# The halo's two tokens in the first MLP: output product with the weights stationary, summed in a tile of their own

### Which function is being tuned?

```python
def sqrelu_mlp(h, w_up, w_down):
    a = jax.nn.relu(h @ w_up)
    return (a * a) @ w_down

for i in range(DEPTH):                      # DEPTH = 2
    h = rmsnorm(x, norm_mix[i])
    if i % 2 == 0:
        dx, new_pool = pool_mixer(h, ...)   # trailing-window means, 15 tokens back
    else:
        dx, new_conv = conv_mixer(h, ...)   # gated depthwise conv, 2 tokens back
    x = x + dx
    x = x + sqrelu_mlp(rmsnorm(x, norm_mlp[i]), w_up[i], w_down[i])
return rmsnorm(x, norm_final), new_pool, new_conv
```

### Which lines change?

For the halo the two `down` steps of each chunk become one step, `down_halo`. Its operands change places: 128 x 128 blocks of `w_down` are stationary, and the two halo columns of `aT` move. Eight blocks of output channels with four matmuls each make 32 matmuls of two columns, all into one bank as 128 partitions x 16 columns. DVE adds this to a new tile `halo_T` (the first chunk copies). After the last chunk of the first MLP a new step `halo_sum` turns `halo_T` back by eight fp32 transposes into two banks, and DVE adds these to the halo's rows of `X`. `down_halo` and `halo_sum` count no slot in `background`.

```diff
 def second_half(it):
     kind = "down" if CHUNKS[ITS[it][0]][0] == "mlp" else "cout"
-    return [(kind, it, t, dh) for t in tiles_of(it) for dh in range(2)]
+    steps = [(kind, it, t, dh) for t in GRP[ITS[it][1]] for dh in range(2)]
+    return steps + ([("down_halo", it)] if HALO in tiles_of(it) else [])
...
         if step[0] in ("up", "down", "cin", "cout"):
             background()
+        if step[0] == "down_halo" and CHUNKS[ITS[step[1]][0]] == ("mlp", 0, 7):
+            seq.append(("halo_sum",))
...
+    halo_T = sb("halo_T", [128, 16], F32)
...
+        elif s[0] == "halo_sum":
+            added[HALO] = due("dv", s, 2)
...
+            elif kind == "down_halo":
+                it = s[1]
+                ci, g = ITS[it]
+                e.wait_ge(dve_ps, due("dv", ("up", it, 3)))
+                e.wait_ge(pool_w, due("w", ("piece", ci, 7)))
+                wait_bank(kp)
+                for d in range(8):
+                    for fb in range(4):
+                        mm = e.matmul(bank(kp)[:, 2 * d:2 * d + 2],
+                                      w_down_of(ci % 2)[:, fb, d * 128:(d + 1) * 128],
+                                      aT[it % 2][:, fb, 256:258], start=fb == 0, stop=fb == 3)
+                mm.then_inc(pe_ps, 1)
+            elif kind == "halo_sum":
+                e.wait_ge(in_conv, 32)
+                e.wait_ge(dve_ps, due("dv", halos[-1]))
+                for half in range(2):
+                    wait_bank(kp + half)
+                    for d4 in range(4):
+                        d = 4 * half + d4
+                        mm = e.transpose(out=bank(kp + half)[0:2, d4 * 128:(d4 + 1) * 128],
+                                         in_=halo_T[:, 2 * d:2 * d + 2], identity=identf)
+                    mm.then_inc(pe_ps, 1)
...
+            elif kind == "down_halo":
+                e.wait_ge(pe_ps, kp + 1)
+                if s == halos[0]:
+                    e.tensor_copy(out=halo_T, in_=bank(kp)[:, 0:16]).then_inc(dve_ps, 1)
+                else:
+                    e.wait_ge(dve_ps, due("dv", halos[halos.index(s) - 1]))
+                    e.tensor_tensor(out=halo_T, in0=bank(kp)[:, 0:16], in1=halo_T, op=ALU.add).then_inc(dve_ps, 1)
+            elif kind == "halo_sum":
+                for dh in range(2):
+                    e.wait_ge(pe_ps, kp + dh + 1)
+                    x = X[0:2, HALO, dh * 512:(dh + 1) * 512]
+                    e.tensor_tensor(out=x, in0=bank(kp + dh)[0:2, :], in1=x, op=ALU.add).then_inc(dve_ps, 1)
```

More of the change, by code:

```diff
@@ L257, in fills @@
         return "DA"
-    if kind in ("pool_mix", "conv_state_out"):
+    if kind in ("pool_mix", "conv_state_out", "halo_sum"):
         return "DD"
-    if kind in ("turn", "up", "down", "cout", "conv_state_in"):
+    if kind in ("turn", "up", "down", "down_halo", "cout", "conv_state_in"):
         return "D"
@@ L429, in build_program @@
     in_stage = [sem(f"in_stage{s}") for s in range(2)]
+    halos = [s for s in seq if s[0] == "down_halo"]
     in_first = [sem(f"in_first{k}") for k in range(8)]
@@ L454, in build_program @@
             last_turn[s[3]] = due("pe", s)
-        if s[0] in ("up", "cin", "down", "cout"):
+        if s[0] in ("up", "cin", "down", "down_halo", "cout"):
             ci = ITS[s[1]][0]
```

### What did one profiled run look like?

How to read it: one execution, slowest core, us unless ns; L and a number is a source line. 1 busy time by engine, 2 the same in 40 slices (tenths; PEclk the granted TensorE clock), 3 DMA queues, 4 the chain that set the end, 5 groups by cost and what they waited for, 6 DMA issues and landing times.

```text
span 1390.5 us, 24611 instructions; the slowest of 8 cores (1384.4 to 1390.5 us)
## 1 busy us (share of the span) xinstructions
PE 1337.8 (96%) x7344; PEld 682.0 (49%) x7344; DVE 873.9 (63%) x1424; ACT 392.2 (28%) x881; POOL 299.9 (22%) x369
## 2 busy tenths in 40 slices
PE   3799999999999999999999999999999999999997
PEld 2555554444444444454545454544444444444464
DVE  5576765555555555667777776755555555555576
ACT  5454421111111111453222234511111111111155
POOL 2421123021110202343304022511112020201033
PEclk9899999999999999999999999999999999999999
DMA  9630035031312312212303021203122130302024
GB/s 296 208 103 2 7 107 170 1 122 31 91 60 63 89 33 77 63 46 77 96 27 122 1 68 55 93 32 120 50 73 87 36 122 1 122 18 74 1 107 167
DMA packets 30140, 108.40 MB, mean 78 GB/s; under 512 B 3849, under 2 KB 4105, under 8 KB 29890
## 3 DMA queue, kind: packets, MB, share of 16 engines
q1 hardware_dynamic: 27378, 97.27, 22.0%
q10 hardware_dynamic: 2640, 9.57, 2.2%
HBM read 97.04 MB, written 9.79 MB: 77 GB/s over the span
## 4 chain that ended last, share of the span: by engine, by line
PE 92%; ACT 2%; DVE 2%; issue 1%; DMA 1%; POOL 1%; ACTq 0%; DVEq 0%; POOLq 0%
PE ps L610 36%; PE ps L598 36%; PE ps L624 12%; PE ps L635 4%; PE ps L586 2%; ACT junk L662 1%; DMA X<-xin 1%; PE ps L573 1%; POOL hb L899 0%; DVE X L832 0%; POOL W L933 0%; ACT sd L665 0%; DVE hT L815 0%; PE ps L552 0%; DVE yb L854 0%
## 5 line engine op out<-in xcount | busy, mean ns | idle before, releaser
L610 PE MATMUL ps<-W,aT 128*128 128x512 bf16 x2368 | 571.1, 380 | 0.9 <-DVE aT L825 0.5
L598 PE MATMUL ps<-hT,W 128*128 128x512 bf16 (+2 forms) x2816 | 559.3, 341 | 8.3 <-DVE hT L815 7.7
L832 DVE TENSOR_TENSOR X<-ps,X 128x512 f32<-128x512 f32 (+1 forms) x736 | 480.2, 683 | 11.3 <-PE ps L610 10.9
L825 DVE TENSOR_TENSOR aT<-ps,r 128x512 bf16<-128x512 f32 (+2 forms) x352 | 209.1, 594 | 400.8 <-ACT r L709 395.8
L709 ACT ACTIVATE r<-ps 128x512 f32<-128x512 f32 (+2 forms) x352 | 182.2, 520 | 776.5 <-PE ps L598 743.2
L598 PEld LDWEIGHTS ps<-hT,W 128*128 128x128 bf16 x2816 | 272.9, 98 | 257.2 <-issue 13.4
L610 PEld LDWEIGHTS ps<-W,aT 128*128 128x128 bf16 x2368 | 227.6, 97 | 254.8 <-issue 6.6
L624 PE MATMUL ps<-hT,W 128*128 128x512 bf16 (+2 forms) x960 | 196.4, 360 | 2.4 <-DVE gT L862 2.4
L933 POOL TENSOR_SCALAR W<-stage,gcolsb 128x512 bf16<-128x512 f32 x120 | 82.6, 704 | 507.8 <-PE ps L598 415.6
L624 PEld LDWEIGHTS ps<-hT,W 128*128 128x128 bf16 x960 | 93.1, 98 | 100.3 <-issue 8.3
L899 POOL TENSOR_SCALAR hb<-X,rs 128x1024 bf16<-128x1024 f32 (+1 forms) x56 | 65.5, 1170 | 253.2 <-ACT rs L669 226.5
(11 more groups left out here) (58 smaller groups left out, 392.4 us busy)
## 6 DMA issues: line engine op xcount, KB each, us to landing
stage<-wst SPq DMA_DIRECT2D x152, 512.0 KB, 4.3
X<-xin ACTq DMA_DIRECT2D x18, 512.0 KB, 7.1
y<-yo SPq DMA_DIRECT2D x18, 512.0 KB, 2.7
X<-wst SPq DMA_DIRECT2D x8, 512.0 KB, 22.3
wpf<-w_pool SPq DMA_DIRECT2D x1, 1024.0 KB, 10.5
psbb<-psb SPq DMA_DIRECT2D x1, 512.0 KB, 12.9
gb0b<-gb SPq DMA_DIRECT2D x1, 512.0 KB, 25.0
gfinb<-gfin SPq DMA_DIRECT2D x1, 512.0 KB, 5.5
```

The costliest lines, as they stand in the source:

```text
L598: mm = e.matmul(bank(kp)[:, 0:n], w_up_of(ci % 2)[:, d, fb * 128:(fb + 1) * 128], hT[:, d, c0:c0 + n], start=d == 0, stop=d == 7)
L610: mm = e.matmul(bank(kp)[0:R, :], aT[it % 2][:, fb, off:off + R], w_down_of(ci % 2)[:, fb, dh * 512:(dh + 1) * 512], start=fb == 0, stop=f ...
L825: e.tensor_tensor(out=aT[it % 2][:, fb, 0:n], in0=bank(kp)[:, 0:n], in1=r_sb[kr % 2][:, 0:n], op=ALU.mult).then_inc(dve_ps, 1)
L832: e.tensor_tensor(out=x, in0=bank(kp)[0:R, :], in1=x, op=ALU.add).then_inc(dve_ps, 1)
```

### How fast was the old version?

| | us |
|---|---|
| median of 3 runs | 1551.33 |
| lowest and highest of them | 1390.16, 1651.61 |
| the profiled execution | 1392.05 |
| its span on the slowest core | 1390.5 |
| spans of all cores | 1384.4 to 1390.5 |
| PE busy | 1337.8 (96%) |
| DVE busy | 873.9 (63%) |
| ACT busy | 392.2 (28%) |
| POOL busy | 299.9 (22%) |

### What happened to the run time?

The kernel needs nearly the same time, 0.44% less.

| | before, us | changed, us |
|---|---|---|
| median | 1391.07 (6 runs) | 1384.55 (6 runs) |
| lowest and highest | 1389.76, 1651.61 | 1382.57, 1386.06 |
| profiled execution | 1392.05 | 1386.06 |
| its span, slowest core | 1390.5 | 1384.5 |
| ratio | | 0.9956, 95% interval 0.9941 to 0.9971 |

By the ratio the changed kernel is 0.44% or 6.1 us faster, 4.0 to 8.2 us by the interval; the two medians lie 6.5 us apart. The median of 1551.33 shown ahead came from three executions, two of which lay far above the rest of the six; the ratio leaves such disturbed ones out.

The account below looks back on a forecast made before the run. PE was taken to bound the first MLP, busy 350.00 of 350.00 us from 200 to 550 us. Span 1390.5 - 15.2 + 6.4 + 1.9 = 1383.6, with 1.55 around it 1385.1 us; range 1380 to 1396.

Parts of the forecast that it names:

- The sum: Whole kernel: span 1390.5 - 15.2 + 6.4 + 1.9 = 1383.6 us, 1385.1 us with the 1.55 us around it; chance 0.60.
- What goes: First MLP: the halo's old matmuls, 1.90 us a chunk (1.74 matmuls, 0.16 stationary shape change), 15.2 us for eight chunks.
- What comes: First MLP: 32 two-column matmuls with weight loads per chunk at 25 ns each, 0.80 us a chunk, 6.4 us for eight.
- The pairs at 41 ns: Rival for the new bursts: loads and matmuls alternate at 41 ns, 10.5 in place of 6.4, 1389.2 us; chance 0.13.
- the 66 ns of the fp32 transposes: Rival for the new bursts: instruction feed sets the pace, priced at 66 ns, 16.9 us, 1395.6 us in all; chance 0.09.
- the serial load of 97 or 107 ns: New bursts: full load shows each time, 24.8 us (1403.5 in all) or 27.3; chance 0.08 shared with serial additions.
- The sum over the same two columns: Rival in the bursts: additions to the same PSUM columns serialise, 34 us, 1412.7 us; chance 0.08 shared with serial loads.
- The sign that was named against the forecast: In the new bursts: matmul starts 40 ns or more apart would show the forecast wrong.
- The turn back: `halo_sum`, once at the first MLP's end: 0.87 us of transposes plus a 1.0 us wait, 1.87 us.
- The wait: PE ahead of `halo_sum` waits for DVE's last addition to `halo_T`: 1.0 us, 0.6 if prompt, 1.4 at worst.
- What was to cost nothing: First MLP: 8 us less DVE work, weight pieces up to three steps later; waits behind the first MLP move along.
- The range: Whole time: 1380 to 1396 us takes in all but the serial case; the likeliest case by itself spans 1381 to 1389.

### Why was the prediction right?

**The sum.** 1385.1 us was forecast and 1384.55 measured; in the stretch 15.2 - 6.4 - 1.9 = 6.9 us were forecast and 7.20 measured. The stretch is what bears the forecast out. That the whole time agrees within 0.6 us is in part luck, since it scatters by 3.5 us with the start-up part and the clock behind the stretch, and the forecast started from one execution that had a fall of the clock of its own.

**What goes.** 15.2 us were put down, 1.90 a chunk. Without the halo's product a chunk is 0.80 us shorter than in the changed kernel, and that one is 1.12 shorter than before: 1.92 a chunk, so 15.4 us. The split into 1.74 for the matmuls and 0.16 for the shape was right in kind; the kernel with the wide stationary gives the shape 0.20.

**What comes.** The choice of 25 ns, from a burst of eight whose blocks had 32 rows, held for 256 loads of 128 rows (median 25 ns, 29 at most). It was taken off a row of only eight matmuls, with an allowance of 0.09 us, so that it held to the nanosecond is more than that row could promise. The pairs at 41 ns, the 66 ns of the fp32 transposes and the serial load of 97 or 107 ns were bounds only. The sum over the same two columns every 25 ns doesn't serialise, which no row of before could show. The sign that was named against the forecast, starts 40 ns or more apart, did not come.

**The turn back.** 0.87 us for the transposes was exact, and two stationary columns in fp32 pay no change of shape: the up behind starts 109 ns after the last transpose, as each transpose after the one before it, and with the turn back later the first transpose starts 549.42 - 547.69 = 1.73 us after the up ahead of it, no more than an up takes. The wait was 0.91 where 1.0 was taken, since PE started 0.25 and not 0.3 behind DVE.

**What was to cost nothing.** DVE's relief was worth nothing where 6.4 of its 8.3 us were given back, and no wait of PE for weights came up. PE's waits within the first MLP, after the start-up part:

```profile
PE ps L641 <- DVE halo_T L864: 0.8, 1, 0.8
```

One step missed by a little: that the parts behind the first MLP keep their waits. On cores whose clock held, the time behind the stretch grew by about 0.5 us. Waits of PE on core 1 from 600 us on, before and after (us in total, times, longest):

```profile
PE ps L624 <- DVE gT L862: 2.4, 1, 2.4
```

```profile
PE ps L655 <- DVE gT L905: 2.7, 2, 2.4
```

A second wait for `gT` of about 0.3 us has opened in the convolution, about half of the 0.5. The order of the steps there is the same, and the kernel with DVE's work given back has `halo_sum` too but not this wait (2.4 us, once). Why it opened was not tried.

**The range.** 1380 to 1396 held every run of the changed kernel (1382.57 to 1386.06). The forecast named no place where the clock could differ between cores, although has cores from 1384.4 to 1390.5 us. In the kernel before, cores 5 and 6 stood at 0.50 for 6.8 us near 850 us and the others didn't, which makes some 2.7 us of that spread, more than a third of the whole gain.

### What carries over to other kernels?

With a handful of tokens, make the weights stationary and let the tokens move: a matmul with its 128 x 128 bf16 load cost 25 ns for 2 columns and 29 for 64, while the tokens as stationary cost the full 216 ns for 512 columns and 0.2 us for going over to a stationary two columns wide and back. There are four times as many matmuls that way, 0.8 us in place of 1.9, so the gain is a factor of about two and not more. An independent step of PE between an accumulation and its turn back hides the wait for DVE; here it won 0.91 us in the stretch and nothing that the whole time shows. Measure a gain of some us in a stretch that starts and ends on the bound engine: here the stretch repeats to 0.04 us while the whole time scatters by 3.5.

### What was not expected of the hardware?

The granted clock fell with PE busy without a gap: at 0.50 right behind 128 matmuls of two columns in a row (3.2 us), and on three of eight cores behind 64 of them and a wait of 0.7 us; 32 in a row never did in 16 core records, nor 64 in eight when no wait followed. Each fall of 3.4 us costs 1.4 to 1.7 us, about a fifth of what the change wins. And small gains can be undone far away: in all 16 core records with the turn back one step later the clock fell in the convolution, near 843 us, where it had fallen on four of 16 of the changed kernel. It fell there on six to eight of eight cores in the other kernels too, so the moved step need not be the reason, and which circumstance decides it is open.
